# A branch ahead of the last fixed round, a last round without picks, and down matrices in column halves

### What does this kernel compute?

```python
# first block: two experts a token, then a gated per-layer embedding
y = routed_experts(xt, e_idx, e_w, w_gate, w_up, w_down)
h = h + gate * (p[i] @ ple_proj_w[i]).astype(F32)

# second block: eight experts a token, then the output
def chunk(args):
    tc, gc = args
    g, u = jnp.split(jnp.einsum('td,edf->tef', tc, w_gu), 2, axis=-1)
    return jnp.einsum('tef,efd->td', jax.nn.silu(g) * u * gc[..., None], w_down)
```

### What was edited?

`rounds` (VectorE and ScalarE) and `moe_pe` (TensorE) now read the number of rounds and branch ahead of the last fixed round. If more rounds are wanted, the last fixed round runs in the usual form. If not, it runs in a form of its own: no picks and no slot columns for a round that will not come, `combine` of the round before is moved between the two halves of the gate and up products, and two products with a matrix of zeros follow the arrival of the second and of the third of the four matrices of the second half. SyncE loads the last four down matrices in two halves of columns, first the four left ones, then the four right ones; the right halves share one semaphore, which the second half of the down products waits for. Both mixtures are changed alike.

```diff
+def rounds(eng, m, ev, body):
     n = all_rounds(eng, m)
-    body(m.FIXED - 1, last=True)
     with eng.If(n > m.FIXED):
-        if before_spare:
-            before_spare()
+        body(m.FIXED - 1)
         with eng.Fori(0, m.most - m.FIXED) as k:
             g = k + m.FIXED
             with eng.If(n > g):
                 body(g)
+    with eng.Else():
+        body(m.FIXED - 1, last=True)
...
+    late = []
     for n in range(m.at_once, 3 * m.E):
...
-        load_piece(sp, m, ev, kind, s, e)
+        if n < 3 * m.E - PER:
+            load_piece(sp, m, ev, kind, s, e)
+        else:
+            assert kind == DOWN
+            m.load_down_half(sp, m.unit[kind, s], e, 0, ev(f"w_in_u{m.unit[kind, s]}"))
+            late.append((m.unit[kind, s], e))
+    for unit, e in late:
+        m.load_down_half(sp, unit, e, 1, ev(m.p + "late_down"))
...
-        slot_columns()
+        if not last:
+            slot_columns()
...
+    def keep_clock():
+
+        for _ in range(2):
+            pe.matmul(ps[:, BT, :], zero, m.iota, start=True, stop=True)
...
         for half in range(2):
-            for name, value in gu_here[half]:
+            if last_one and half == 1:
+                combine(g, "comb")
+            for n, (name, value) in enumerate(gu_here[half]):
                 pe.wait_ge(ev(name), value)
+                if last_one and half == 1 and 0 < n < PER - 1:
+                    keep_clock()
...
-        pe.wait_ge(ev(m.p + "oneh"), g + 2)
-        if not final:
+        if not last_one:
+            pe.wait_ge(ev(m.p + "oneh"), g + 2)
             pick(0)
-        if not isinstance(g, int) or g > 0:
-            combine(g, "comb")
+            if not isinstance(g, int) or g > 0:
+                combine(g, "comb")
         pe.wait_ge(ev(m.p + "hid"), g + 1)
-        slots()
+        if not last_one:
+            slots()
...
-        if final:
-            pick(0)
-        else:
+        if not last_one:
             pe.wait_ge(ev(m.p + "Te"), g * 2 + 3)
             pick(1)
...
         for n in range(2):
+            if n == 1 and late:
+                pe.wait_ge(ev(m.p + "late_down"), 16 * PER)
...
-        if final:
-            pe.wait_ge(ev(m.p + "Te"), g * 2 + 3)
-            pick(1)
...
     with pe.If(total > m.FIXED):
+        fixed(m.NQ - 1, 0, late=True)
         with pe.Fori(0, m.most - m.FIXED) as k:
...
-    if behind_rounds:
-        behind_rounds()
-    combine(total, "quarter")
+        if behind_rounds:
+            behind_rounds()
+        combine(total, "quarter")
+    with pe.Else():
+        fixed(m.NQ - 1, 0, late=True, last_one=True)
+        if behind_rounds:
+            behind_rounds()
+        combine(m.FIXED, "quarter")
```

More of the change, by code:

```diff
@@ L80 @@
     pass
-def rounds(eng, m, ev, body, before_spare=None):
+def rounds(eng, m, ev, body):
     body(0)
@@ L351, in one @@
             act.activation(m.sg, ps[:, BG, 0:256], ACT.Silu).then_inc(ev(m.p + "silu"), 1)
-        rows_out(g * 2 + 3, 0)
         if not last:
+            rows_out(g * 2 + 3, 0)
             rows_out(g * 2 + 4, 1)
@@ L358, in one @@
             act.activation(m.ys[:, 0:512], ps[:, BD, :], ACT.Copy, scale=m.sc[:, 1:2]).then_inc(ev(m.p + "ya"), 1)
-        if last:
-            rows_out(g * 2 + 4, 1)
     rounds(act, m, ev, one)
@@ L462, in one, with moe_pe @@
         dve.drain()
-        dve.tensor_copy(m.sc, m.scn)
+        if not last:
+            dve.tensor_copy(m.sc, m.scn)
         split(slice(512, 1024), "split")
[L465 to L472, removed]
+    rounds(dve, m, ev, one)
+def moe_pe(pe, m, ev, ps, zero, shared=None, behind_rounds=None):
     def slots():
@@ L519, in moe_pe, with one @@
     pe.wait_ge(ev(m.p + "sc0"), 1)
-    def one(g, gu, down, gu_here=((), ()), down_here=()):
+    def keep_clock():
+        for _ in range(2):
+            pe.matmul(ps[:, BT, :], zero, m.iota, start=True, stop=True)
+    def one(g, gu, down, gu_here=((), ()), down_here=(), late=False, last_one=False):
         pe.wait_ge(ev(m.p + "Te"), g * 2 + 2)
@@ L539, in one @@
             last.then_inc(ev(m.p + "jobrows"), 1)
-        final = isinstance(g, int) and g == m.FIXED - 1
-        pe.wait_ge(ev(m.p + "oneh"), g + 2)
-        if not final:
+        if not last_one:
+            pe.wait_ge(ev(m.p + "oneh"), g + 2)
             pick(0)
-        if not isinstance(g, int) or g > 0:
-            combine(g, "comb")
+            if not isinstance(g, int) or g > 0:
+                combine(g, "comb")
         pe.wait_ge(ev(m.p + "hid"), g + 1)
-        slots()
+        if not last_one:
+            slots()
         for k in range(2):
@@ L566, in one, with fixed @@
             last.then_inc(ev(m.p + "down"), 1)
-        if final:
-            pe.wait_ge(ev(m.p + "Te"), g * 2 + 3)
-            pick(1)
-    for i in range(m.NQ):
-        waited = set()
-        for r in range(m.R[i]):
[L574 to L583, removed]
+    def fixed(i, r, **kw):
+        if i in m.halves:
+            which = ((2, 3, 2, 3), (0, 1, 0, 1))[r]
+        else:
+            which = (0, 1, 2, 3) if r == 0 or i in m.whole else (0, 1, 0, 1)
+        places = [place(PER * i + w) for w in which]
+        new = [s for s in sorted(set(places)) if first_round(m, s) == m.begin[i] + r]
+        here = [[(f"w_in_u{m.unit[kind, s]}", m.landed[kind, s]) for s in new] for kind in range(3)]
+        one(m.begin[i] + r, [[m.unit[half, s] for s in places] for half in range(2)], [m.unit[DOWN, s] for s in places],
+            here[:2], here[DOWN], **kw)
+    for i in range(m.NQ - 1):
+        for r in range(m.R[i]):
+            fixed(i, r)
+    assert m.R[-1] == 1
     pe.wait_ge(ev(m.p + "list"), 1)
@@ L926, in load_down1, with load_down_half1 @@
                 "o (p k) n -> p (o k n)", p=P)).then_inc(sem, 16)
+        def load_down_half1(eng, unit, e, n, sem):
+            eng.dma_start(m1.unit_at(unit).rearrange("p (k n) -> p k n", k=2)[:, :, n * 512:n * 512 + 512],
+                          A["w_down"][0][bass.ds(e, 1)].rearrange(
+                              "o (p k) (h n) -> h p (o k) n", p=P, h=2)[n]).then_inc(sem, 16)
+        m1.load_down_half = load_down_half1
         m1.load_gu, m1.gu_inc, m1.load_down = load_gu1, 32, load_down1
@@ L991, in load_down2, with load_down_half2 @@
                 "o (p k) n -> p (o k n)", p=P)).then_inc(sem, 16)
+        def load_down_half2(eng, unit, e, n, sem):
+            eng.dma_start(m2.unit_at(unit).rearrange("p (k n) -> p k n", k=2)[:, :, n * 512:n * 512 + 512],
+                          A["w_exp_down_2"][0][bass.ds(e, 1)].rearrange(
+                              "o (p k) (h n) -> h p (o k) n", p=P, h=2)[n]).then_inc(sem, 16)
+        m2.load_down_half = load_down_half2
         m2.load_gu, m2.gu_inc, m2.load_down = load_gu2, 16, load_down2
@@ L2007, in p_transposes @@
                     last.then_inc(ev("p_T"), 1)
-                moe_pe(pe, m1, ev, ps, behind_rounds=p_transposes)
+                moe_pe(pe, m1, ev, ps, zero[:], behind_rounds=p_transposes)
                 def ple_project(t):
@@ L2650, in _ @@
                 shared_up(3)
-                moe_pe(pe, m2, ev, ps, shared_down)
+                moe_pe(pe, m2, ev, ps, zero[:], shared_down)
 INPUTS = [
```

### What does the profiler show before the change?

One profiled execution on the slowest core, in us unless ns is written; L12 is line 12 of the kernel. 1 busy time (PEld: TensorE's weight loads), 2 busy tenths in 40 slices (PEclk: granted clock), 3 DMA queues, 4 the chain that ended last, 5 costly groups with the idle time before them and its releaser, 6 DMA issues.

```text
span 1286.8 us, 21730 instructions
## 1 busy us (share of the span) xinstructions
PE 1143.1 (89%) x7581; PEld 619.8 (48%) x7581; DVE 592.2 (46%) x1664; ACT 229.8 (18%) x490; POOL 31.1 (2%) x172
## 2 busy tenths in 40 slices
PE   6899999986676978999988998998999989979995
PEld 5566645442222437844444445653444445535443
DVE  3555447431111223999766626544344424434442
ACT  2013322110000322010235313110000000000000
POOL 1001100000000000000110001000000000000000
PEclk9899898997777988999999997999999989989998
DMA  9997757999999880364331546599999999999994
GB/s 328 380 344 257 279 206 255 374 414 413 413 413 390 343 294 27 131 217 175 131 130 67 183 186 229 241 374 422 421 419 420 420 421 421 419 420 421 420 420 196
DMA packets 105746, 400.02 MB, mean 311 GB/s; under 512 B 12694, under 2 KB 21400, under 8 KB 76976
## 3 DMA queue, kind: packets, MB, share of 16 engines
q1 hardware_dynamic: 104704, 398.16, 78.9%
q10 hardware_dynamic: 816, 0.52, 0.2%
q0 software_dynamic: 128, 0.03, 0.0%
HBM read 397.60 MB, written 1.07 MB: 310 GB/s over the span
## 4 chain that ended last, share of the span: by engine, by line
PE 48%; DMA 7%; SPq 2%; DVE 2%; ACT 2%; issue 1%; ACTq 1%; DVEq 0%
PE ps L2503 17%; PE ps L530 11%; DMA ring<-in_w_exp_gu 7%; PE ps L563 6%; PE ps L486 5%; PE ps L499 3%; PE ps L2539 3%; SPq L986 1%; PE ps L476 1%; PE ps L2641 1%; SPq L228 1%; PE ps L549 0%; ACTq L1093 0%; DVE big L2303 0%; DVE big L2301 0%
## 5 line engine op out<-in xcount | busy, mean ns | idle before, releaser
L530 PE MATMUL ps<-ring,big 128*32 128x512 f32 x1552 | 266.3, 647 | 44.3 <-DMA ring<-in_w_up 25.3
L530 PE MATMUL ps<-big 128*32 128x512 f32 x576 | 138.2, 675 | 29.6 <-DMA big<-in_w_up 16.6
L530 PEld LDWEIGHTS ps<-ring,big 128*32 128x32 f32 x1552 | 72.4, 118 | 164.8 <-issue 164.8
L2503 PE MATMUL ps<-ring,big 128*128 128x512 f32 x320 | 139.5, 598 | 1.4 <-ACTq L1085 0.9
L486 PEld LDWEIGHTS ps<-big 128*128 128x128 bf16 x1776 | 104.4, 98 | 30.3 <-issue 28.0
L486 PE MATMUL ps<-big 128*128 128x128 bf16 x1776 | 113.5, 219 | 1.4 <-ACT big L337 1.4
L2289 DVE SCALAR_TENSOR_TENSOR big<-big 128x256 f32<-128x256 f32 x240 | 105.7, 481 | 9.3 <-issue 0.4
L563 PE MATMUL ps<-ring,big 128*32 128x512 f32 x624 | 101.8, 595 | 0.0
L2503 PEld LDWEIGHTS ps<-ring,big 128*128 128x128 f32 x320 | 61.3, 192 | 77.8 <-issue 76.0
L563 PE MATMUL ps<-big 128*32 128x512 f32 x448 | 79.9, 595 | 0.0
L499 PE MATMUL ps<-parts,slot_tok 128*128 128x512 f32 x280 | 75.0, 410 | 3.6 <-issue 3.6
(11 more groups left out here) (496 smaller groups left out, 1338.8 us busy)
## 6 DMA issues: line engine op xcount, KB each, us to landing
ring<-in_w_exp_gu SPq DMA_DIRECT2D x86, 1024.0 KB, 24.4
ring<-in_w_exp_down SPq DMA_DIRECT2D x37, 1024.0 KB, 24.7
big<-in_w_exp_gu SPq DMA_DIRECT2D x36, 1024.0 KB, 25.1
ring<-in_w_in SPq DMA_DIRECT2D x15, 2048.0 KB, 8.7
ring<-in_w_ada SPq DMA_DIRECT2D x12, 2048.0 KB, 16.6
big<-in_w_exp_down SPq DMA_DIRECT2D x24, 1024.0 KB, 24.7
ring<-in_w_gate SPq DMA_DIRECT2D x41, 512.0 KB, 14.1
ring<-in_w_up SPq DMA_DIRECT2D x41, 512.0 KB, 15.7
```

What stands on the lines that cost most here:

```text
L530: last = pe.matmul(ps[rows, BG, :], m.xsT[:, k, rows], m.gu(gu[half][j], k % HALF), start=(k == 0), stop=(k == KC - 1), skip_group_check=True)
L2503: last = pe.matmul(bank, lhs(k), rhs(k), start=(k == 0 and start), stop=(k == kk - 1))
```

### What were the times without the change?

| what | us |
|---|---|
| median of 3 runs | 1289.1 (1287.65 to 1289.49) |
| the profiled execution's own time | 1288.68 |
| span of the profiled execution | 1286.8 |
| PE (TensorE matmul) busy | 1143.1 (89%) |
| DVE (VectorE) busy | 592.2 (46%) |
| ACT (ScalarE) busy | 229.8 (18%) |
| round sums, L530 PE MATMUL | 266.3 + 138.2 |
| down products, L563 PE MATMUL | 101.8 + 79.9 |
| picks, L486 PE MATMUL | 113.5 |
| adding back, L499 PE MATMUL | 75.0 |

### What was expected?

Weights were taken to set the pace up to the second half of the last gate and up products, with a little-overlapped TensorE and VectorE chain behind. 1289.1 - 7 - 2 = 1280.1; predicted 1280.3 us, 8 in 10 between 1277.0 and 1284.5.

### What happened to the run time?

Run time stayed within half a per cent, down by 0.43%.

The changed kernel took 0.9957 of the time of the kernel before, 95% interval 0.9941 to 0.9972, from 20 runs of each; on 1289.1 us that is 5.5 us less (3.6 to 7.6). The medians of those runs were 1285.7 and 1292.08 us, 6.4 us apart. The profiled execution took 1283.77 us with a span of 1281.9 us, 4.9 us less than the span before. The forecast was 1280.3 us, with 1277.0 to 1284.5 as its range. The sign was right and the size, 8.8 us, too large: the measured median lies 1.2 us above the range.

The account below looks back on a forecast made before the run.

Parts of the forecast that it names:

- The tail: Second mixture, behind the down products: VectorE's split about 2.5 us, add-back's right half about 1.1; end near 1276.5, not 1283.7.
- The branch in its new place: Second mixture, last round: branch taken earlier, left down products start some 4.5 us earlier, down products end near 1272.5, not 1275.0.
- The zero products: Second half of the last gate and up products, second mixture: if they keep the clock, about 2.3 of 6.24 us go.
- The rival that I named: Jump over the larger block: TensorE waits for instructions longer than the weight wait hides, both mixtures; near 1293 us; slower 0.04.
- The halves: Last down matrices: right halves limit, landing about 1270.5 in the second mixture; in the first, left products ahead save about 1.8 us.
- What the first mixture hands on: End of the first mixture: 2 us saved there, which the embedding passes on in full.
- 7 + 2 us: Forecast savings: 7 us at the end of the second mixture, 2 us at the end of the first.

### Why was the prediction right in its sign and wrong in its size?

The main cause of the 5.5 us is the tail of the second mixture: from the end of the last down products to the end of the last add-back it took 8.68 us before and 3.79 after. Before, TensorE spent this time on a last pick that nobody read (1.47 us), on 3.56 us in which it waited for nothing but its own instructions, and on an add-back at half clock (3.67 us). After, only VectorE's scaling and split and the right half of the add-back, 1.2 us, are left. The first mixture adds 1.7 us of its own, of which 0.5 us reached the second.

Of the 5.4 us between the forecast 1280.3 and the measured 1285.7, 3.0 us are the base: the forecast stood on the median of 3 runs, 1289.1, and that of 20 runs is 1292.08. The other 2.4 us are the size of the gain, by these medians, and the steps below tell of it.

- **The tail: right.** I forecast about 4.0 us from the down products to the end of the add-back. It was 3.79. The parts named for it, 2.5 us for VectorE and 1.1 for the right half, add up to 3.6, and the left half did not run at once, it waited 0.56 us for VectorE's split.

- **What in the tail costs: neither part alone.** The kernel before without TensorE's branch has a tail of 3.87 us, the kernel before without the last picks one of 3.81. Each alone takes all of it, and the two gains don't add. The reason is a floor: VectorE's split follows the down products at its own pace, and TensorE is on the path only where it comes to the add-back later than the split. The pick, the branch and the half clock together made it late; either cut makes it early enough, since with the pick gone the branch also cost less, 1.46 us of idle, and the clock stayed up. In full runs each of the two kernels gained about half of what the change gains (0.9977 and 0.9976), with intervals wide enough for the 4.9 us of the tail.

- **The branch in its new place: the step that failed.** The forecast let the left down products start 4.5 us earlier and the down products end near 1272.5, with the branch hidden in the wait for weights. They started 0.26 us earlier, at 1271.10, and ended at 1274.74. TensorE stood idle for 4.48 us at the branch, 3.04 of them after the weights had landed at 1250.55, and this idle cost the clock: the first half of the gate and up products took 6.39 us with a mean granted clock of 0.56. TensorE then came out of the add-back of the round before at 1262.0, and there the zero products stood, 3.43 us with all weights there, so the second half started at 1265.4, almost 5 us behind the landing. With the branch taken out of the changed kernel, the stretch up to the end of the add-back was 2.39 us shorter and every half waited for DMA only; with the zero products taken out it was 1.28 us shorter. The zero products alone made nothing late: without the branch they fitted into the wait for weights. The branch without the zero products cost 1.1 us (31.79 against 30.68): the second half was about 1 us late, the right down products waited 1.97 us for their matrices all the same, and behind that wait the clock fell. Only the two together cost the full 2.39 us. With the branch out the left down products started 5.7 us behind the second half's start, against 10.3 before: the 4.5 us of the forecast.

- **The rival that I named was this mechanism, and I gave it too little.** I had it as a way to a slower kernel, a wait for instructions longer than the wait for weights. In part it came true in the second mixture: it took some 2.4 us of the 7, not all. In the window of the idle TensorE the trace shows one packet of instructions among the weights (the DMA queues from 1249 to 1253.6 us, after: packets' MB and share of 16 engines' span):

```profile
q1 hardware_dynamic: 272, 1.87, 98.6%
q8 instruction: 1, 0.02, 1.5%
```

  and in the kernel before, from 1276 to 1280 us, the only traffic of the queues was two such packets:

```profile
q8 instruction: 1, 0.02, 1.4%
q14 instruction: 1, 0.01, 0.8%
```

  The larger one (q8) belongs to TensorE's branch. With that branch taken out, no packet of this queue starts from 1243 to 1256 us in the changed kernel, nor from 1271 to 1280 us in the kernel before, and over the whole span q8 carries 59 and 60 packets for 63 each, while q14 keeps its 36 and 35. The packet itself is short, about 0.9 us in the kernel before and 1.1 after (its share times 16 engines times the window). TensorE's next product came 2.4 to 2.9 us after the start of this packet wherever the branch held it up: packet at 1277.4 and product at 1280.02 in the kernel before, 1250.7 and 1253.59 after, 1276.3 and 1278.76 without the last picks. So the length of the idle goes with the moment at which the packet starts. Without the last picks it started 1.0 us before the down products ended, and the idle was 1.46 us; in the kernel before it started 1.0 us after the last pick, and the idle was 3.56 us.

  The Trainium skill, in "Runtime: NRT & Kernel Launch", section "Instruction fetch mechanics", says that a taken branch whose target isn't in the two blocks at hand forces a fetch before the engine goes on. The trace agrees: the packet goes with the branch, and the engine goes on behind it. What fills the 1.5 to 1.8 us between the packet's end and the next product, and what sets the moment at which it starts, stays open.

- **The zero products: no use shown, and their price not counted.** I took them as free in the wait for weights, and as what keeps the clock. They were free where TensorE was on time, as in the first mixture. In the second they stood behind the late branch. Without them the second half ran at full clock in both mixtures all the same, and the first mixture lost nothing (16.16 against 16.37 us).

- **The halves: right in one mixture.** I took the landing of the right halves as the limit in both. In the first it is: the right down products waited 3.02 us for it, and whole matrices cost 2.8 us there. In the second TensorE came at 1271.1, when both halves were there (the last packets of weights start before 1271.0, near the 1270.5 of the forecast), and whole matrices cost 0.1 us. Without TensorE's branch the right halves were the limit in the second mixture too, as forecast: 2.79 us of waiting.

- **What the first mixture hands on: the second miss.** I forecast that the embedding passes on its 2 us. The second block began 1.95 us earlier (481.90 to 479.95 us), but VectorE's steps near 507 us were only 0.97 us earlier, and in the last rounds 0.5 us. One us went between 488 and 507 us, where TensorE's granted clock was lower after. Windows of the kernel after:

```profile
474.00:495.00 21.00, 10.29 (x34) 8.49 (x35) 8.52 (x29) 11.18 (x23) 1.33 (x11) 0.51 0.46 172
```

  and of the kernel before, the same work 2 us later:

```profile
476.00:497.00 21.00, 10.24 (x39) 8.66 (x39) 8.52 (x29) 11.17 (x23) 1.34 (x11) 0.63 0.44 164
```

  The mean clock was 0.51 against 0.63. Whether this is so in every execution, two profiles can't tell.

The sum, then: forecast 7 + 2 us; in the profiled executions 4.66 + 0.5 us at the end of the add-back (1283.68 to 1278.53), and what follows it, the stores above all, took 0.25 us longer, which leaves the 4.9 us of the spans.

What stays open: how much of the 5.5 us each cut brings in full runs. The times of one kernel spread over 10 us, and the eight traces alone begin the last rounds of the second mixture at moments up to 4.6 us apart. The kernels with one cut lie at 3 us, with intervals from 0 to 6 and from 1 to 5. Each stretch is read from one execution of its kernel.

### What carries over to other kernels?

Before a branch is moved into a wait, put its cost at what the same branch shows exposed elsewhere in the trace, 3.56 us here, plus the half clock that such an idle brings, and see whether the wait covers both. Look in the trace for the packet of instructions that goes with it: here TensorE went on 2.4 to 2.9 us after its start, and what counts is how much work TensorE still had in hand then. Several delays in front of the same floor don't add: cutting one may take the whole gain, so look first at what follows when TensorE is on time. Filler products for the clock belong only where TensorE is surely early, since behind a late engine they are part of the path; here the kernel did no worse without them.

### What did the runs show of the hardware?

The cost of the same taken branch of TensorE was not a constant. Idle at it was 0.23 us in the first mixture of the kernel before, 3.56 us in the second; 1.47 and 1.46 us in the two mixtures of the kernel before without the last picks; 4.48, 4.30 and 4.39 us in the second mixture of the changed kernel, the one without zero products and the one with whole matrices. The Trainium skill, in "Advanced Engine Details and Errata", section "Control Flow Timing", puts the compare and branch itself at about 108 ns. The shortest of these idles, 0.23 us, is about twice that, and the longest some 40 times. The spread goes with the packet of instructions that comes with the branch: where the idle was 0.23 us, the packet started at 429.8, 2.5 us before TensorE ran out of work, and where it was 3.56 us, it started 1.0 us after. From its start to TensorE's next product it took 2.4 to 2.9 us in all seven.

The clock did not follow the length of the last idle alone. In the second mixture TensorE kept 2.4 GHz over 2.79 us of idle ahead of the right down products where zero products had run before (right half 1.92 us), and fell behind only 1.97 us of idle where none had (right half 2.37 us, and the add-back then 3.51 us for eight products, part of it a wait). But zero products don't decide it either. In the first mixture of the same kernel without them, TensorE kept 2.4 GHz over 2.83 us of idle; in that of the changed kernel without TensorE's branch, where they had run, the left down products fell to a mean granted clock of 0.79 behind 0.55 us of idle. What sets it, these traces don't show.
